# Token lists from one-hot products, expert rows scattered to token order, and moments on ACT in an encoder layer with 32 experts

## The chip, the core and the metric

The kernel runs on one core of a Trainium2 chip. Its time is device microseconds of one execution, and a kernel's time is the median of several. The engines are PE (matrix products), DVE (VectorE), ACT (ScalarE), POOL (GpSimd) and SP (which issues DMAs only). Each follows its own queue of instructions in order; semaphores tie them together.

## What is computed

One layer of an encoder for 1024 prompt tokens, 32 sample tokens and 16 meta tokens of width 1024, in float32. The attention part does not change. What matters here is the end of the layer:

```python
mix = (sigmoid(ga) * (oa @ w_oa) + sigmoid(gb) * (ob @ w_ob)) @ w_out
h = layer_norm(ALPHA * x + mix, ln1_g, ln1_b)
g_sel = argmax(h @ w_rg + b_rg)                       # 1 of 4 groups
top_v, top_i = top_k(e_logits[rows, g_sel], 2)        # 2 of 8 experts in it
gate = softmax(top_v) * softmax(g_logits)[g_sel]
f = sum over the 2 experts of gate * (silu(h @ w_gate[e]) * (h @ w_up[e])) @ w_down[e]
y = layer_norm(ALPHA * h + f, ln2_g, ln2_b)
```

There are 32 experts of inner width 512. A token's two rows are computed in blocks of 128 rows of one expert; here 40 blocks.

## The kernel before

`build` writes the queues of the five engines out by hand. Products are made in three passes over a high part and a low part of each operand: ACT rounds the high part, DVE subtracts it to get the low part, PE multiplies. `link` on DVE makes an operation's successor wait for it.

**Out-projection, norm and router.** The 1056 tokens are nine tiles, `NTL` = 9, eight of 128 rows and one of 32. For tile t, PE makes 48 products of 512 columns (L828 to L830), in the middle of them (k = 7) it transposes the normed rows of tile t-1 (`turn_rows`), and behind them it makes the router's logits of tile t-1 (`route_logits`, L802) and the places of tile t-2 (`route_places`, L811, L812). DVE adds the residual and takes the statistics (`norm1`, L1457; `stats`), then chooses group and experts of tile t-1 (`route`, L1467 to L1499) and reads its places (`place`). POOL makes 1/sigma (`rstd`), ACT normalises (L1099), POOL multiplies by the gain (L1702) and adds the bias (L1719), which gives `h_done`; SP writes the rows to `h_rows`.

**Lists of tokens.** A token's place in its expert's list is the number of tokens before it that chose the expert. Per tile POOL writes token numbers with two indirect DMAs of single elements into `tok_table` in device memory (`enter`, L1709). Behind the last tile the table is read back (L1725), turned by PE (L844) and copied to `tokens` (L1567). Meanwhile DVE counts blocks, makes their running sum in steps of doubling distance (L1540, L1541), and works out a table of blocks (L1548 to L1561), which gives `plan`.

**Experts.** For block b POOL gathers 128 rows (`fetch`), PE transposes them (L852), multiplies by gate and up halves (L874 to L876), transposes the hidden rows (L858) and multiplies by the down matrix (L890 to L892). Each expert's weights are six loads of 1 MB (L421). ACT drains a finished block to `yb` (`drain_y`, L1133) and writes it by a plain DMA to `y_rows`, block after block. Rows of `y_rows` beyond the 32nd block are filled before that, near 312 us, by one 8 MB write. In the first expert DVE makes the low parts of gate and up (8 pieces), then of the first rows (`rest_x(0)`), then of the down matrix (4 pieces). After block 0 it works out where each token's rows lie (`ydest`, L1631 to L1641).

**Tail.** For tile t POOL gathers each token's two rows with two indirect DMAs into `yg` (`collect`, L1773; 18 of them, five buffers). ACT scales the first (`scale_y`, L1206), DVE adds the second (L1659) and the residual (L1661), takes the statistics, POOL makes 1/sigma (L1695, L1698), ACT normalises (L1099), POOL multiplies by the gain (L1702), DVE adds the bias (`shift2`, L1653), SP writes. The queues in the tail are:

```python
ACT:  scale_y(0); for t: scale_y(t + 1); normalise(t)
DVE:  for t: two additions of t; stats(t); shift2(t - 1)
POOL: collect(0..3); for t: rstd(t); gain(t); collect(t + 4)
```

## Time and profile before

| | us |
|---|---|
| median of three runs | 1818.17 (1817.80 to 1828.08) |
| profiled execution, as a run | 1827.15 |
| its span | 1825.4 |
| PE busy | 1634.4 (90%) |
| DVE busy | 1139.5 (62%) |
| ACT busy | 870.8 (48%) |
| POOL busy | 259.8 (14%) |

Rows give a start and a duration in microseconds from the span's start, the engine, the line of the kernel, the operation, and out<-in by names. `x8` is a merged group of eight. What stands in brackets is the engine's idle time before it and what ended that. A product's duration overlaps the next one's, so that the distance between starts is what one costs. All durations are of the one profiled execution.

### The profile page before, as it was taken

To read this page: it belongs to the slowest core of one execution; us is meant where nothing else is said; L and a number is where in the kernel's file an instruction comes from. 1 tells how busy PE (TensorE), PEld (TensorE's weight loads), DVE (VectorE), ACT (ScalarE), POOL (GpSimd) and SP (SyncE) were. 2 spreads that over 40 slices of the span, in tenths; PEclk is the share of its full clock that TensorE was granted. 3 is DMA by queue.
4 is the path that set the end of the run, shared out by engine and by line. 5 is a ranking of instruction groups with operands and counts; after the bars stand their busy time and mean duration, and the time that the engine had idled before them with its cause. 6 is when DMAs were issued, how large, how long until landed. Compare 5 with 4: busy or idle time off the path is not lost. (4 is left out here: it accounts for less than half of the span.)

```text
span 1825.4 us, 27916 instructions
## 1 busy us (share of the span) xinstructions
PE 1634.4 (90%) x9539; PEld 1374.9 (75%) x9540; DVE 1139.5 (62%) x1815; ACT 870.8 (48%) x1354; POOL 259.8 (14%) x282
## 2 busy tenths in 40 slices
PE   8999999988979999978992999999999999999900
PEld 8988888666669999976871778887777887777700
DVE  3466564788752222225888684468886666888856
ACT  3134444666641111113223584467885565878822
POOL 0000000000000000002553111112111111121156
PEclk9999999799889999999995999999999999999955
DMA  4101001600001111114215886769997587999853
GB/s 183 53 24 36 24 24 73 242 1 2 1 36 35 63 40 34 57 56 159 81 50 167 314 330 215 266 251 402 389 406 260 201 332 291 381 401 398 335 173 123
DMA packets 60303, 315.37 MB, mean 173 GB/s; under 512 B 7553, under 2 KB 8337, under 8 KB 35665
## 3 DMA queue, kind: packets, MB, share of 16 engines
q1 hardware_dynamic: 45536, 263.26, 38.0%
q0 software_dynamic: 8944, 30.31, 5.1%
q10 hardware_dynamic: 5760, 20.97, 2.8%
q8 instruction: 40, 0.66, 0.2%
q14 instruction: 23, 0.18, 0.0%
HBM read 271.86 MB, written 42.66 MB: 172 GB/s over the span
## 5 line engine op out<-in xcount | busy, mean ns | idle before, releaser
L1574 DVE TENSOR_TENSOR we_lo<-we_raw,we_hi 128x1024 fp32r<-128x1024 f32 x384 | 449.0, 1218 | 53.7 <-ACT we_hi L1142 53.7
L1142 ACT ACTIVATE we_hi<-we_raw 128x1024 fp32r<-128x1024 f32 x384 | 377.8, 1048 | 71.9 <-issue 42.2
L874 PE MATMUL ps<-we_hi,xb_hi 128*128 128x512 f32 x640 | 257.8, 403 | 5.8 <-DVE we_lo L1574 3.7
L876 PE MATMUL ps<-we_hi,xb_lo 128*128 128x512 f32 x640 | 251.6, 393 | 0.0
L875 PE MATMUL ps<-we_lo,xb_hi 128*128 128x512 f32 x640 | 251.2, 393 | 0.0
L456 PE MATMUL ps<-xT_hi,win_hi 128*128 128x358 f32 (+1 forms) x432 | 145.2, 336 | 8.3 <-DVE win_lo L1234 8.3
L874 PEld LDWEIGHTS ps<-we_hi,xb_hi 128*128 128x128 f32 x640 | 121.1, 189 | 41.1 <-DVE we_lo L1574 13.3
L457 PE MATMUL ps<-xT_lo,win_hi 128*128 128x358 f32 (+1 forms) x432 | 141.3, 327 | 0.0
L876 PEld LDWEIGHTS ps<-we_hi,xb_lo 128*128 128x128 f32 x640 | 121.0, 189 | 26.8
L458 PE MATMUL ps<-xT_hi,win_lo 128*128 128x358 f32 (+1 forms) x432 | 141.0, 326 | 0.0
L875 PEld LDWEIGHTS ps<-we_lo,xb_hi 128*128 128x128 f32 x640 | 121.3, 189 | 23.0
L890 PE MATMUL ps<-we_hi,hb_hi 128*128 128x512 f32 x320 | 136.2, 426 | 0.1
L772 PE MATMUL ps<-xT_hi,wmix_hi 128*128 128x352 f32 x384 | 126.6, 330 | 6.6 <-DVE wmix_lo L1395 6.6
L1731 POOL TENSOR_TENSOR tick<-const 1x1 f32<-1x1 f32 x82 | 43.8, 535 | 614.6 <-PE ps L852 578.4
L892 PE MATMUL ps<-we_hi,hb_lo 128*128 128x512 f32 x320 | 126.5, 395 | 0.0
L891 PE MATMUL ps<-we_lo,hb_hi 128*128 128x512 f32 x320 | 126.1, 394 | 0.0
L773 PE MATMUL ps<-xT_lo,wmix_hi 128*128 128x352 f32 x384 | 124.9, 325 | 0.0
L774 PE MATMUL ps<-xT_hi,wmix_lo 128*128 128x352 f32 x384 | 124.8, 325 | 0.0
L1582 DVE TENSOR_TENSOR hid<-sg,ps 128x256 f32<-128x256 f32 x80 | 33.4, 418 | 102.7 <-ACT sg L1146 102.7
L456 PEld LDWEIGHTS ps<-xT_hi,win_hi 128*128 128x128 f32 x432 | 81.7, 189 | 9.2 <-DVE win_lo L1234 8.0
L918 ACT ACTIVATE U<-ps 128x358 f32<-128x358 f32 (+1 forms) x54 | 25.3, 469 | 121.9 <-PE ps L458 121.5
L457 PEld LDWEIGHTS ps<-xT_lo,win_hi 128*128 128x128 f32 x432 | 81.8, 189 | 0.4
(308 smaller groups left out, 3217.4 us busy)
## 6 DMA issues: line engine op xcount, KB each, us to landing
we_raw<-w_moe SPq DMA_DIRECT2D x192, 1024.0 KB, 7.9
y_rows<-yb ACTq DMA_DIRECT2D x40, 512.0 KB, 7.9
wmix_raw<-w_mix SPq DMA_DIRECT2D x24, 512.0 KB, 3.4
win_raw<-w_u SPq DMA_DIRECT2D x18, 512.0 KB, 3.4
y_rows<-U SPq DMA_DIRECT2D x1, 8192.0 KB, 33.6
xT_raw<-xT SPq DMA_DIRECT2D x8, 536.0 KB, 8.3
kvb<-U SPq DMA_DIRECT2D x1, 4224.0 KB, 13.3
wout_raw<-w_out SPq DMA_DIRECT2D x8, 512.0 KB, 11.2
```

The source lines that it names most:

```text
L456: pe.matmul(o, whi[n][:, kk, :], xh[:, kk, a:b], start=kk == 0, stop=False)
L457: pe.matmul(o, whi[n][:, kk, :], xl[:, kk, a:b], start=False, stop=False)
L458: return pe.matmul(o, wlo[n][:, kk, :], xh[:, kk, a:b], start=False, stop=kk == KD - 1)
L772: pe.matmul(o, ghi[n][:, k, :], hi, start=first, stop=False)
L874: pe.matmul(o, xb_hi[:, k, :], e_hi[half][:, c], start=k == 0, stop=False)
L875: pe.matmul(o, xb_hi[:, k, :], e_lo[half][:, c], start=False, stop=False)
L876: last = pe.matmul(o, xb_lo[:, k, :], e_hi[half][:, c], start=False, stop=k == KD - 1)
L890: pe.matmul(o, hb_hi[:, k, :], e_hi[2][:, cols], start=k == 0, stop=False)
L891: pe.matmul(o, hb_hi[:, k, :], e_lo[2][:, cols], start=False, stop=False)
L892: last = pe.matmul(o, hb_lo[:, k, :], e_hi[2][:, cols], start=False, stop=k == 3)
L1142: act.activation(e_hi[n][:, c], e_raw[n][:, c], ACT.Copy).then_inc(s("e_hi"), 1)
L1574: dve.tensor_tensor(e_lo[n][:, c], e_raw[n][:, c], as_f32(e_hi[n][:, c]), ALU.subtract).then_inc(s("e_split"), 1)
```

## The change

Lists: a token's two choices become two one-hot tiles on DVE (`mark`: one marks the slot in a list of 128, the other carries the token's number at its expert's column), and PE multiplies them (`fill_tokens`), 18 products that add up to the table in PSUM. `tok_table`, its zeros, its 18 element scatters, its reading back and its transposes go. The choice of experts (`route`), the places and the weights are made for batches of 4, 3 and 2 tiles instead of single ones, with reductions and comparisons instead of max and index search. The running sum over experts is one scan. The table of blocks now stands behind `tokens` in DVE's queue.

Experts: a finished block is scattered by POOL (`give`) to `y_rows` in token order, a token's two rows side by side; unused slots go to spare rows. The 8 MB fill and `ydest` go. For the first expert the low parts come in the order down, gate, up, and the rows behind all of them.

Tail: SP loads whole tiles (1 MB, seven buffers). DVE makes two additions with both weights (divided by ALPHA), ACT makes sum and sum of squares (`moments`), POOL makes 1/sigma out of them (`rstd2`).

```diff
-YB = 5
+YB = 7
+BATCH = [(0, 4), (4, 7), (7, NTL)]
+RING = 4
@@ sync, after the experts
+            sp.wait_ge(s("y_sent"), 16 * nb)
+            def load_y(t):
+                M = rows_of(t)
+                sp.dma_start(yg[t % YB][0:M, :, :], y_rows[2 * P * t:2 * P * t + 2 * M, :].rearrange("(p k) d -> p k d", k=2)
+                             ).then_inc(s(f"y_got{t % YB}"), 16)
@@ tensor, out-projection
+            def route_places(b):
+                t0, t1 = BATCH[b]
+                o = ps[:, 6, PLACES:PLACES + NE * (t1 - t0)]
+                pe.wait_ge(s("r_chosen"), b + 1)
...
+            def fill_tokens(n0, n1):
+                for n in range(n0, n1):
+                    M = rows_of(n // 2)
+                    pe.wait_ge(s("r_onehot"), n + 1)
+                    pe.matmul(ps[:, 7, 0:NCOL], at_slot[n % RING][0:M, :], at_col[n % RING][0:M, :], start=n == 0,
+                              stop=n == 2 * NTL - 1, skip_group_check=True).then_inc(s("r_filled"), 1)
...
+                    elif k == 3 and t in (6, 7):
+                        fill_tokens(4 * (t - 6), 4 * (t - 5))
+                    elif k == 4 and t in (5, 8):
+                        route_places((t - 5) // 3)
                     elif k == 7:
                         turn_rows(t - 1)
...
-                if t >= 2:
-                    route_places(t - 2)
+            fill_tokens(8, 12)
             turn_rows(NTL - 1)
+            fill_tokens(12, 14)
             route_logits(NTL - 1)
...
+            route_places(2)
+            pe.matmul(ps[:, 0, 0:NE], ones, seen[3][:], start=True, stop=True).then_inc(s("r_count"), 1)
+            fill_tokens(14, 18)
@@ scalar
-                act.wait_ge(s("rows_out"), 16 * (NTL - 1) + 16 * done)
+                act.wait_ge(s("give_step"), 2 * done - 1)
...
-                act.dma_start(y_rows[bass.ds(P * (done - 1), P), :], yb[:]).then_inc(s("rows_out"), 16)
...
-            for n in range(3):
+            for n in (2, 0, 1):
                 round_third(n, 0)
...
+            def moments(t):
+                M, v, f = rows_of(t), mv[t % 2], yg[t % YB]
+                act.wait_ge(s("y_sum"), t + 1)
+                act.activation(f[0:M, 1, :], f[0:M, 0, :], ACT.Copy, accum_out=v[0:M, 0:1]).then_inc(s("y_tot"), 1)
+                act.wait_ge(s("y_tot"), t + 1)
+                act.activation(v[0:M, 1:2], v[0:M, 0:1], ACT.Copy, scale=-1.0 / D).then_inc(s("y_mean"), 1)
+                act.wait_ge(s("y_mean"), t + 1)
+                act.activation(f[0:M, 1, :], f[0:M, 0, :], ACT.Square, bias=v[0:M, 1:2], accum_out=v[0:M, 2:3]
+                               ).then_inc(s("y_var"), 1)
-            scale_y(0)
+            moments(0)
             for t in range(NTL):
                 if t + 1 < NTL:
-                    scale_y(t + 1)
-                normalise(NTL + t, rows_of(t), yg[t % YB][0][0:rows_of(t), :])
+                    moments(t + 1)
+                normalise(NTL + t, rows_of(t), t % 2, yg[t % YB][0:rows_of(t), 0, :])
@@ vector
+            def mark(n0, n1):
+                for n in range(n0, n1):
+                    t, k, M = n // 2, n % 2, rows_of(n // 2)
+                    if n >= RING:
+                        dve.wait_ge(s("r_filled"), n - RING + 1)
+                    dve.tensor_tensor(at_slot[n % RING][0:M, :], count[0:M, 0:P],
+                                      slot[0:M, t, k:k + 1].to_broadcast([M, P]), ALU.is_equal)
+                    dve.scalar_tensor_tensor(out=at_col[n % RING][0:M, :], in0=count[0:M, :],
+                                             scalar=colx[0:M, t, k:k + 1],
+                                             in1=rank[0:M, t, k:k + 1].to_broadcast([M, NCOL]),
+                                             op0=ALU.is_equal, op1=ALU.mult).then_inc(s("r_onehot"), 1)
...
+                if t in (5, 8):
+                    place((t - 5) // 3)
                 norm1(t)
                 if t:
-                    route(t - 1)
-            route(NTL - 1)
-            place(NTL - 1)
+                    take_logits(t - 1)
+                if t in (4, 7):
+                    route((t - 4) // 3)
+                if t in (5, 8):
+                    mark(*((0, 4) if t == 5 else (8, 14)))
+                    weights((t - 5) // 3)
+                if t == 6:
+                    mark(4, 8)
+            take_logits(NTL - 1)
+            route(2)
+            place(2)
+            mark(14, 18)
...
+            rest_third(2, 0)
             rest_third(0, 0)
             rest_third(1, 0)
             rest_x(0)
-            rest_third(2, 0)
...
             for t in range(NTL):
-                M, n = rows_of(t), t % YB
-                f = yg[n][0][0:M, :]
-                dve.wait_ge(s("c_scaled"), t + 1)
...
+                dve.wait_ge(s(f"y_got{t % YB}"), 16 * (t // YB) + 16)
+                link(dve.scalar_tensor_tensor(out=f, in0=f, scalar=prow[0:M, t, 0:1], in1=hkeep[0:M, t, :],
                                               op0=ALU.mult, op1=ALU.add))
...
-                stats(NTL + t, M, f)
+                dve.scalar_tensor_tensor(out=f, in0=y[0:M, 1, :], scalar=prow[0:M, t, 1:2], in1=f, op0=ALU.mult,
+                                         op1=ALU.add).then_inc(s("y_sum"), 1)
                 if t:
                     shift2(t - 1)
             shift2(NTL - 1)
@@ gpsimd
+            def give(done):
+                column = pool.value_load(blk_i[0:1, 1, bass.ds(done - 1, 1)], min_val=0, max_val=NE * NTL - 1)
+                pool.tensor_copy(idx[:, 1:2], dest[:, bass.ds(column, 1)]).then_inc(s("idx_out"), 1)
+                pool.wait_ge(s("idx_out"), done)
+                pool.wait_ge(s("y_read"), 2 * done)
+                settle(2 * done - 1)
+                pool.indirect_dma_start(out=y_rows, out_offset=bass.IndirectOffsetOnAxis(ap=idx[:, 1:2], axis=0),
+                                        in_=yb[:], in_offset=None).then_inc(s("y_sent"), 16)
+                pool.wait_ge(s("y_sent"), 16 * done)
+                settle(2 * done)
...
+            rstd2(0)
             for t in range(NTL):
-                M = rows_of(t)
-                rstd(NTL + t, M)
-                gain(NTL + t, yg[t % YB][0][0:M, :], g2[0:M, :])
-                if t + YB - 1 < NTL:
-                    collect(t + YB - 1)
+                if t + 1 < NTL:
+                    rstd2(t + 1)
+                gain(NTL + t, yg[t % YB][0:rows_of(t), 0, :], g2[0:rows_of(t), :])
```

## Rows read from the trace of the kernel before

**Rows 1.** Busy time by stretch (columns: stretch, length, busy us of each engine, granted clock, DMA share, GB/s)
```profile
840.70:952.80 112.10, 110.24 (x587) 89.44 (x585) 91.79 (x247) 27.25 (x52) 59.08 (x44) 1.00 0.19 68
1000.00:1738.00 738.00, 733.87 (x3360) 583.50 (x3360) 543.60 (x630) 496.31 (x690) 115.47 (x157) 0.99 0.84 320
```

**Rows 2.** The chain of work that ended last, in the tail (start, us, what)
```profile
1738.17 1.09 ACT yb L1133 x2
...
1744.15 5.25 DMA yg<-y_rows,ydest
1749.42 1.16 ACT yg L1206
...
1758.94 2.35 POOL yg L1702
...
1767.07 2.34 POOL yg L1702
...
1818.69 1.21 DVE on L1653
```

**Rows 3.** Timeline of DVE in the tail (start, us, engine, line, operation)
```profile
1761.33 1.22 DVE L1653 TENSOR_TENSOR on<-yg,b 128x1024 f32<-128x1024 f32 x1 [1.83 <-POOL yg L1702]
...
1763.78 1.24 DVE L1661 SCALAR_TENSOR_TENSOR yg<-hkeep,yg 128x1024 f32<-128x1024 f32 x1
```

**Rows 4.** Timelines of PE, DVE and POOL, one tile of the out-projection
```profile
896.13 1.94 PE L802 MATMUL ps<-wr,hT 128*128 128x36 f32 x16
...
896.33 1.22 DVE L1457 SCALAR_TENSOR_TENSOR hkeep<-xn,ps 128x1024 f32<-128x1024 f32 x1 [0.52 <-PE ps L830]
...
901.78 2.40 POOL L1702 TENSOR_TENSOR hkeep<-hkeep,g 128x1024 f32<-128x1024 f32 x1 [1.36 <-ACT hkeep L1099]
904.26 2.40 POOL L1719 TENSOR_TENSOR hkeep<-hkeep,b 128x1024 f32<-128x1024 f32 x1
```

**Rows 5.** Groups by line and shape, ACT and PE (busy us, mean ns, idle before)
```profile
L1142 ACT ACTIVATE we_hi<-we_raw 128x1024 fp32r<-128x1024 f32 x384 | 377.8, 1048 | 71.9 <-issue 42.2 <-ACT yb L1133 17.5 <-DMA we_raw<-w_moe 12.1
...
L1099 ACT ACTIVATE yg<-yg,mv 128x1024 f32<-128x1024 f32 x8 | 9.9, 1240 | 39.4 <-POOL mv L1698 39.4
...
L487 PE MATMUL ps<-U,const 128*128 128x358 f32 x20 | 6.8, 463 | 0.0
```

**Rows 6.** DMA queues from 1640 to 1680, and the landings of L421 from 1022 to 1040
```profile
q0 software_dynamic: 288, 1.05, 7.9%
q10 hardware_dynamic: 288, 1.05, 6.4%
...
DMA to landing us min/median/max: 4.8/4.8/4.9
```

**Rows 7.** Timelines of DVE and POOL where they meet
```profile
847.16 2.58 DVE L1438 TENSOR_TENSOR ms_lo<-mT,ms_hi 128x1024 fp32r<-128x1024 f32 x1 [3.27 <-ACT ms_hi L1084]
...
860.30 2.07 DVE L1486 TENSOR_SCALAR exk<-rt 128x2 f32<-128x2 f32 x1
862.41 2.72 DVE L1488 TENSOR_SCALAR onehot<-const,exk 128x32 f32<-128x32 f32 x2
...
859.96 2.38 POOL L1702 TENSOR_TENSOR hkeep<-hkeep,g 128x1024 f32<-128x1024 f32 x1 [1.36 <-ACT hkeep L1099]
```

**Rows 8.** Timeline of PE around its wait at the second expert
```profile
1023.95 0.50 PE L874 MATMUL ps<-we_hi,xb_hi 128*128 128x512 f32 x1 [3.73 <-DVE we_lo L1574]
...
1025.38 0.63 PE L876 MATMUL ps<-we_hi,xb_lo 128*128 128x512 f32 x1
```

**Rows 9.** Timelines of DVE and PE from the last tile to the first expert
```profile
952.85 1.21 DVE L1457 SCALAR_TENSOR_TENSOR hkeep<-xn,ps 32x1024 f32<-32x1024 f32 x1 [1.95 <-PE ps L830]
...
983.80 0.17 DVE L1561 TENSOR_SCALAR blk_i<-blk 1x49 int32<-1x49 f32 x1
...
988.21 9.16 DVE L1574 TENSOR_TENSOR we_lo<-we_raw,we_hi 128x1024 fp32r<-128x1024 f32 x8
...
999.93 0.80 PE L874 MATMUL ps<-we_hi,xb_hi 128*128 128x512 f32 x1 [2.01 <-DVE xb_lo L1588]
```

More of the change, by code:

```diff
@@ L256, in build @@
         assert r.at <= work
-        tab_i = r.take("tab_i", [TABR, 3, P], I32)
-        tab_f = r.take("tab_f", [TABR, 3, P])
-        tokens = r.take("tokens", [P, NE * NTL], I32)
+        tokens = r.take("tokens", [P, NCOL], I32)
+        ring_at = r.at
+        at_col = [r.take(f"at_col{n}", [P, NCOL]) for n in range(RING)]
+        count = r.take("count", [P, NCOL])
+        seen = [r.take(f"seen{n}", [P, NE]) for n in range(len(BATCH) + 1)]
         assert r.at <= work
@@ L290, in build @@
         last_blk = r.take("last_blk", [1, NE], I32)
[L291 to L293 removed]
+        rank = r.take("rank", [P, NTL, 2])
+        spare = r.take("spare", [P, 1])
         scratch_end = r.at
@@ L800, in route_logits @@
                     pe.wait_ge(s("r_read"), t)
+                done = sum(t >= t1 for _, t1 in BATCH)
+                if done:
+                    pe.wait_ge(s("r_loc"), done)
                 for k in range(KD):
@@ L1501, in place @@
[L1501 to L1513 removed]
+                dve.tensor_tensor(lg[0:M, t, :], ps[0:M, 6, 0:NR], rbias[0:M, :], ALU.add).then_inc(s("r_read"), 1)
@@ new lines, in weights @@
+            def weights(b):
+                t0, t1 = BATCH[b]
+                t = slice(t0, t1)
+                dve.wait_ge(s("r_exp"), 2 * b + 2)
+                link(dve.tensor_reduce(gsum[:, t, :], gexp[:, t, :], AX.X, ALU.add))
+                link(dve.scalar_tensor_tensor(out=eden[:, t, :], in0=second[:, t, :], scalar=1.0, in1=gsum[:, t, :],
+                                              op0=ALU.add, op1=ALU.mult))
+                link(dve.tensor_scalar(eden[:, t, :], eden[:, t, :], ALPHA, None, ALU.mult))
+                link(dve.reciprocal(prow[:, t, 0:1], eden[:, t, :]))
+                link(dve.tensor_tensor(prow[:, t, 1:2], prow[:, t, 0:1], second[:, t, :], ALU.mult))
@@ L1730, in step @@
                 pool.wait_ge(s("pool_step"), count)
-                pool.tensor_tensor(tick[:], zero[0:1, :], zero[0:1, :], ALU.add).then_inc(s("pool_step"), 1)
+                pool.tensor_tensor(tick[:, 0:1], zero[0:1, :], zero[0:1, :], ALU.add).then_inc(s("pool_step"), 1)
             def fetch(b, first):
@@ L1739, in fetch @@
                     step(2 * b)
-                pool.tensor_copy(idx[:], tokens[:, 0:1] if first else tokens[:, bass.ds(column, 1)]
+                pool.tensor_copy(idx[:, 0:1], tokens[:, 0:1] if first else tokens[:, bass.ds(column, 1)]
                                  ).then_inc(s("idx_set"), 1)
@@ L1746, in fetch, with settle @@
                                         ).then_inc(s("x_got"), 16)
+            def settle(count):
+                pool.wait_ge(s("give_step"), count)
+                pool.tensor_tensor(tick[:, 1:2], zero[0:1, :], zero[0:1, :], ALU.add).then_inc(s("give_step"), 1)
+            def give(done):
[8 more added lines that the diff above has]
+                settle(2 * done)
             def more_blocks(e, b):
@@ L1752, in more_blocks @@
                         fetch(more + 1, False)
-            pool.wait_ge(s("tokens"), 2)
+                        give(more)
+            pool.wait_ge(s("tokens"), 1)
             fetch(0, True)
```

356 lines of the change are left out of this document (182 added, 174 removed).

## Prediction

> **What bounds the kernel now.** I read the busy time by stage first, then the timeline of each stage that the diff touches. The stages are: the out-projection with the first norm and the router (840.7 to 952.8), its end (952.8 to 973), the plan of the blocks (973 to 1000), the experts (1000 to 1738) and the tail (1738 to 1825.4). Through the experts PE is busy 733.87 of 738 us [rows 1], so nothing done beside it there is worth anything. PE also fills the out-projection, 110.24 of 112.1 us [rows 1]. In the other three stages, 134.6 us together, PE waits for chains over the other engines, and there the change works.
>
> The tail is paced by POOL [rows 2]: its gain multiply starts at 1758.94 and again at 1767.07, 8.13 us apart, because two gathers, two small operations, ACT's normalise and the multiply (2.35) follow one another. From the first landed row (1749.42) to the end of the last addition (1818.69 + 1.21) are 70.5 us.
>
> In the out-projection a tile takes 14.1 us. Call D0 the start of DVE's residual addition; in [rows 4] D0 = 896.33. The statistics are done by D0 + 3.1, POOL multiplies by the gain from D0 + 5.45 to 7.85 and adds the bias from D0 + 7.93 to 10.33.
>
> **Change in the tail.** The 18 gathers are replaced by whole-tile loads, and POOL's gathers leave the 8.13 us cycle. But look at who waits for whom. DVE's queue is now: sum(0), sum(1), shift2(0), sum(2), shift2(1), and shift2(t-1) waits for gain(t-1). ACT's queue is moments(0), moments(1), normalise(0), moments(2), normalise(1): normalise(t) stands behind moments(t+1), which waits for sum(t+1), which stands behind shift2(t-1). So gain(t-1), shift2(t-1), sum(t+1), moments(t+1), normalise(t), gain(t) is one closed chain. Before, what stood ahead of normalise(t) was scale_y(t+1), which needs the gathered rows alone. The sum around the new chain:
> - DVE, shift2 and two weighted additions, 1761.33 to 1765.02 [rows 3]: 3.69.
> - ACT, a copy that accumulates (1.05, as the same shape in [rows 5], plus the accumulator's read 0.19), a one-column scale 0.19, the square 1.05 + 0.19, with three hand-overs: 2.8.
> - normalise 1.24 [rows 5]; POOL's three small operations, under 1.3 together, lie beside it.
> - gain 2.35 [rows 2], and 0.2 of hand-overs.
> This is 10.3 us against 8.13. The first gain ends 11.9 us after the first landing in either order (before: 1749.42 to 1761.29; after: two sums 5.1, a second moments until 8.2, normalise, gain). Then seven cycles of 10.3, the last gain 2.4 and the last shift 1.2: 87.6 against 70.5, **+17**. The bounds are +13 (hand-overs at nothing, moments 2.3) and +25 (POOL's small operations twice as long, 2.5 instead of 1.3, which outlasts normalise by 1.2 a cycle).
>
> The way to the first landing: before, 1738.17 (yb leaves PSUM) to 1749.42 = 11.3. After: 1.1 drain, 0.8 for the tick and the issue, a scatter that no row shows (at most the 5.25 of a gather [rows 2], at least half of it; I take 4.5, as it is posted like a gather), then a 1 MB load at 4.8 as in the lightly loaded stretch [rows 6]: 11.2. **0**, bounds -2 and +2.
>
> **Change in the out-projection.** Removed: the places of seven tiles on PE, 0.45 each (4 records of 0.11), -3.2. Added: 8 one-hot products of 288 columns; a 358-column product of this type is two records of at most 0.46 [rows 5], so some 0.5 each, +4.0, and the places of two batches, 16 records of 0.11 as the router's (the 16 of [rows 4] take 1.77 until the next begins), +1.8. DVE's counting tables before the first norm add about 0.5. Work: **+3**.
>
> The waits weigh more. Batch 0 (tiles 0 to 3) is routed by DVE behind norm1(4), and PE wants its result at k = 4 of tile 5: behind logits(3) (1.77) and 24 products of 0.227, that is D0 + 7.2. DVE begins at D0 + 3.3 with 22 linked operations. By shape (0.16 to 0.20 for up to 32 elements, 0.28 for 128, plus 0.035 between two) they take 5.3: ready at D0 + 8.6 if nothing stops them. Something does. POOL's two passes lie exactly there. [rows 7]: a DVE operation with a pointer scalar on 2 elements takes 2.07 us and ends with POOL's multiply; the next starts with POOL's addition and ends with it. A plain 1024-element tensor_tensor with both inputs in SBUF, usually 1.22, takes 2.58 across POOL's first multiply. Operations that read PSUM or have one input and a constant pass freely. Of the 22, 15 read two SBUF operands. Eleven are over by D0 + 5.8; one slips between POOL's passes; the rest run from 10.4 and end at D0 + 13.1. PE waits 5.9 us, and the same for batch 1 in tile 8.
>
> The trace's two kinds of stalled operation do not include small tensor_tensor ones. The Trainium skill, SBUF — State Buffer, section "Who interferes with whom", says that any DVE instruction with two SBUF inputs contends with a GpSimd instruction reading SBUF, and that the second to issue fully blocks. By it these stall as in my sum; without it each batch waits 1.4 instead of 5.9. It speaks against this change, and the 2.58 row agrees.
>
> Marks: per mark a 128-column comparison (0.28) and a 288-column one with two inputs (0.44), 0.79 with spacing. Three fit before POOL's multiply, the fourth waits until D0 + 11.1; PE, at k = 3, is there at D0 + 5.8 and spends 1.5 on the first three. It waits 3.9, in tiles 6 and 7. Waits: 2 x 5.9 + 2 x 3.9 = **+19.6**.
>
> Clock. [rows 8]: after an idle 3.73 PE runs a few products at full rate, then eight at 0.43 instead of 0.23 (1.2 instead of 2.4 GHz), 1.6 us lost. After the idle 1.9 at 851 the granted clock stays 1.00 over the stage [rows 1]. Four waits of 3.9 or more: **+6.4**, bounds 0 and 8.
>
> **From the last tile to the first expert.** With D0 = 952.85 [rows 9], token lists are ready when DVE goes on to the low parts, 988.2 = D0 + 35.4, and PE starts the experts at 999.93 = D0 + 47.1. After: the last marks of batch 1 stand behind POOL again (D0 + 12.5); PE, at 1.2 GHz, fills, transposes and gives logits by 16.1; route(2), 24 operations, 5.2; place(2) 1.6 after a PE step of 1.1; four marks 3.2; block counts with one scan 1.1; token lists 0.9: D0 + 29.2, six microseconds earlier. But the block table (975.7 to the last row of it at 983.80, 8.3 us) ran before while the list went to memory and back, and now comes behind the lists: D0 + 37.5. DVE's order then puts all 12 low parts (1.15 each, [rows 9]: eight in 9.16) ahead of the first rows; before, eight. 37.5 + 13.8 + 1.3 = D0 + 52.6. **+5.5**, bounds +2 and +8. The lists' earlier arrival buys nothing. After block 0 DVE works out row addresses for 3.9 us while PE waits 3.73 [rows 8]; they shrink to some 2.4: **-1.5**.
>
> **Experts.** Scatters replace plain writes, 40 of 0.5 MB. Bounds: a software-queue packet costs 175 ns (7.9% of 16 engines in 40 us for 288) against 142 (6.4%) [rows 6]. DMA is 1.00 busy there, so at worst 0.3 us for each of some 30 blocks, +9; below, nothing. ACT no longer waits on its own DMA issue, but PE does not wait for that. Loads land in 8 to 9 us and no PE wait ends on one, so I take **0**. The 8 MB fill near 312 us is removed; only SP waited for it: 0.
>
> **Sum.** 17 + 0 + 3 + 19.6 + 6.4 + 5.5 - 1.5 + 0 = +50. It is made against the profiled execution, span 1825.4 (1827.15 as a run); the runs' median is 1818.17, and the difference is added to it: **1868**.
>
> **Rivals.**
> - Small operations slip past POOL: batches wait 1.4 each, marks nothing, no clock loss, the tokens stage +3. 17 + 3 + 2.8 + 3 - 1.5 = +24: 1842. For it: no row has a small tensor_tensor stalled. Against: the 2.58 row.
> - The scatters fill the DMA queues (1.00 busy): PE then waits on loads in rows of single-block experts, 1868 + 9 = 1877. Against: margin of landed loads.
> - Not slower: the tail's chain does not close, because the sums run ahead, and ACT's 4.1 us a tile paces it: 11.9 + 8 x 4.1 + 1.2 = 46 instead of 70.5, -24.6; with the light waits above, -17: 1801. It decides once sum(2) starts before gain(0) has ended; the queue order as written forbids it, and only a misreading of it would allow this.
> - The change's earlier lists and shorter waits make up for the light variant's work, with a cycle of 9.6: about +14, 1832.
>
> Chances: forecast 0.50, small operations slip past 0.23, DMA 0.10, the fourth 0.10, not slower 0.07. About 1% (18 us) is what a measurement can tell from no change. Faster by over 1% takes the last case with more luck: 0.05; within 1%: 0.12; slower: 0.83. Range 1836 to 1886: it holds the first three cases, whose own bounds are 1840 to 1884.
>
> **What would show it.** In the tail: POOL's gains 10.3 us apart, DVE's sum(t+1) starting only after shift2(t-1). In the out-projection: PE waits of 4 to 6 us in tiles 5, 6, 7 and 8, ended by DVE's seen and at_col; DVE operations of some 2.4 us that end with POOL's multiply or addition. Before the experts: DVE going through 12 low parts while PE waits, tokens ready earlier and not used. In the experts: blocks of 17.9 and 18.5 us as before. I am wrong if gains come 4 us apart, if the batches' operations stay under 0.3 us beside POOL, or if blocks grow.

## The result, and the profile after

The changed kernel takes 1860.93 us in the median of four runs (1858.07 to 1865.41); the kernel before took 1821.04 beside it (1817.8 to 1828.08). The ratio is 1.0215, 95% interval 1.0184 to 1.0245: slower by 2.1%, 39.9 us, and the whole interval lies above 1. The profiled execution has a span of 1860.2 us against 1825.4, a difference of 34.8.

I cut both profiled executions at the same five places. "Tile 0" and "tile 8" are the starts of DVE's residual addition of the first and of the last tile, "first expert" is PE's first product of the experts, "last yb" the last copy of yb out of PSUM.

| stage (us) | before | after | difference | predicted |
|---|---|---|---|---|
| start to tile 0 | 840.7 | 830.8 | -9.9 | 0 |
| tile 0 to tile 8 | 112.1 | 131.0 | +18.9 | +29 |
| tile 8 to the first expert | 47.1 | 56.4 | +9.3 | +5.5 |
| first expert to last yb | 738.8 | 741.6 | +2.8 | -1.5 |
| last yb to the end | 86.7 | 100.4 | +13.7 | +17 |

**By stage.** Busy time by stretch of the changed kernel (columns as in [rows 1]): the out-projection from tile 0 on, the way to the first expert, and the experts.

```profile
830.78:961.83 131.05, 118.35 (x595) 94.07 (x593) 70.89 (x147) 24.84 (x33) 48.13 (x32) 0.95 0.16 58
961.83:1018.17 56.34, 17.68 (x75) 11.78 (x74) 44.61 (x98) 16.46 (x22) 25.16 (x11) 0.55 0.32 124
1018.17:1759.00 740.83, 727.94 (x3360) 587.13 (x3360) 541.00 (x620) 492.99 (x690) 237.74 (x314) 0.99 0.83 319
```

PE did nearly the same work as in [rows 1] (595 products against 587, 3360 against 3360), but in the out-projection it was busy 118.35 of 131.05 us and not 110.24 of 112.10, at a granted clock of 0.95 instead of 1.00. POOL's busy time in the experts doubled, 237.74 against 115.47: it now sends the scatters too.

**Who waited.** Waits of PE over the same 930 us (us in total, times, longest).

```profile
PE ps L889 <- DMA xg<-h_rows,idx: 18.8, 7, 7.9
PE ps L911 <- DVE xb_lo L1700: 14.1, 1, 14.1
PE ps L836 <- DVE seen L1562: 10.8, 2, 5.7
...
PE ps L836 <- DVE seen L1564: 5.8, 1, 5.8
```

L836 is the places of a batch, L911 the first product of an expert, L889 the transposes of gathered rows. The new waits are on seen and, unforeseen, on xg: 7.9 of the 18.8 us on xg stand before the first block, where the kernel before waits 8.2, and the other 10.9, in six places, are new. The 14.1 us on xb_lo were 2.01 before [rows 9].

**The tail.** Timelines of POOL, DVE and ACT (start, us, engine, line, operation, and in brackets the idle time before it and who ended it).

```profile
1778.54 2.34 POOL L1804 TENSOR_TENSOR yg<-yg,g 128x1024 f32<-128x1024 f32 x1
...
1788.56 2.34 POOL L1804 TENSOR_TENSOR yg<-yg,g 128x1024 f32<-128x1024 f32 x1
...
1780.92 1.22 DVE L1758 TENSOR_TENSOR on<-yg,b 128x1024 f32<-128x1024 f32 x1 [6.27 <-POOL yg L1804]
1782.06 1.28 DVE L1764 SCALAR_TENSOR_TENSOR yg<-yg,prow,hkeep 128x1024 f32<-128x1024 f32 x1
1783.37 1.28 DVE L1766 SCALAR_TENSOR_TENSOR yg<-yg,prow 128x1024 f32<-128x1024 f32 x1
...
1784.69 1.06 ACT L1240 ACTIVATE yg<-yg 128x1024 f32<-128x1024 f32 x1 [6.22 <-DVE yg L1766]
...
1787.25 1.23 ACT L1136 ACTIVATE yg<-yg,mv 128x1024 f32<-128x1024 f32 x1
```

Read it in a circle. The gain begins at 1778.54 and ends at 1780.9; only then does DVE shift (1780.92), add twice (1782.06, 1783.37); ACT's copy starts with the end of the second sum (1784.69), its normalise at 1787.25, and the next gain at 1788.56. The period is 10.02 us, where [rows 2] had 8.13. POOL's two gathers are gone from the circle, and DVE and ACT's moments have come in.

**A batch of the router beside POOL.** Timelines of DVE, POOL and PE, tile 4 to 5.

```profile
891.27 2.33 DVE L1515 SCALAR_TENSOR_TENSOR em<-ed,falling 128x32 f32<-128x32 f32 x1
893.63 0.19 DVE L1516 TENSOR_REDUCE erank<-em 128x4 f32<-128x32 f32 x1
893.85 2.16 DVE L1542 TENSOR_TENSOR eoh<-falling,erank 128x32 f32<-128x32 f32 x1
...
891.15 2.39 POOL L1804 TENSOR_TENSOR hkeep<-hkeep,g 128x1024 f32<-128x1024 f32 x1 [1.36 <-ACT hkeep L1136]
893.62 2.34 POOL L1812 TENSOR_TENSOR hkeep<-hkeep,b 128x1024 f32<-128x1024 f32 x1
...
898.79 0.79 PE L836 MATMUL ps<-chosen,const 128*128 128x128 f32 x2 [5.79 <-DVE seen L1564]
```

POOL's gain takes 2.39 us from 891.15. A DVE operation of 32 columns with two SBUF inputs, normally 0.19, begins at 891.27 and ends just behind it, 2.33 later; one with a single input passes in 0.19; the next with two inputs ends with POOL's addition, after 2.16. PE waits 5.79 us for the end of this list.

**The last tile and the low parts.** Timelines of POOL and DVE, tile 8 to the first expert.

```profile
965.02 4.22 POOL L1797 TENSOR_TENSOR mv<-mv,const 32x1 f32<-32x1 f32 x1 [15.35 <-DVE mv L1490]
...
1004.67 12.30 POOL L1818 TENSOR_TENSOR tick<-const 1x1 f32<-1x1 f32 x1 [6.04 <-PE ps L889]
...
965.17 0.50 DVE L1597 SCALAR_TENSOR_TENSOR at_col<-count,colx,rank 128x288 f32<-128x288 f32 x1
...
1003.23 13.70 DVE L1686 TENSOR_TENSOR we_lo<-we_raw,we_hi 128x1024 fp32r<-128x1024 f32 x12
```

Here DVE keeps POOL out. A power on 32 numbers takes POOL 4.22 us while DVE's marks follow one another without a pause, and a one-element addition (tick) takes 12.30 us while DVE goes through its twelve low parts. It is not so beside every row of marks: in tiles 5 and 6, beside four marks of the same shapes, POOL's power on 128 numbers takes 0.63 us and its gain 2.51 and 2.50.

### The profile page after: what moved, and what is told of

Read it like the earlier page. It is cut to its first block, busy times and chain, and to the rows that moved or that the text cites. A ratio compares the mean times of both kernels' runs of the same rounds, so it can differ in the third digit from the quotient of the medians.

```text
span 1860.2 us, 28167 instructions
## 1 busy us (share of the span) xinstructions
PE 1636.0 (88%) x9558; PEld 1381.4 (74%) x9559; DVE 1109.4 (60%) x1669; ACT 877.8 (47%) x1369; POOL 353.5 (19%) x413
## 4 chain that ended last, share of the span: by engine, by line
PE 53%; DVE 7%; issue 6%; POOL 4%; DMA 2%; ACT 2%; POOLq 1%; SPq 0%; DVEq 0%; ACTq 0%
PE ps L911 6%; PE ps L913 6%; PE ps L912 6%; PE ps L792 5%; PE ps L793 5%; PE ps L794 5%; PE ps L927 3%; PE ps L929 3%; PE ps L928 3%; PE ps L889 2%; PE ps L870 1%; PE ps L871 1%; PE ps L872 1%; DMA xg<-h_rows,idx 1%; POOL yg L1804 1%
## 5 line engine op out<-in xcount | busy, mean ns | idle before, releaser
L911 PE MATMUL ps<-we_hi,xb_hi 128*128 128x512 f32 x640 | 256.7, 401 | 16.1 <-DVE xb_lo L1700 14.1
L911 PEld LDWEIGHTS ps<-we_hi,xb_hi 128*128 128x128 f32 x640 | 120.6, 188 | 47.7 <-DVE xb_lo L1700 14.5
```

The lines of the kernel that those rows point to most:

```text
L911: pe.matmul(o, xb_hi[:, k, :], e_hi[half][:, c], start=k == 0, stop=False)
```

## The experiments

All are the changed kernel with the edit named, except one. Each was profiled; where a ratio is given, it comes from several executions beside as many of the kernel before. In this table are the five stages of every profiled execution, cut as above.

| kernel | to tile 0 | tiles | to expert | experts | rest | span | median of runs, ratio to before |
|---|---|---|---|---|---|---|---|
| before | 840.7 | 112.1 | 47.1 | 738.8 | 86.7 | 1825.4 | 1821.04 (beside after) |
| before_again | 833.6 | 112.1 | 46.4 | 738.3 | 86.6 | 1817.1 | 1818.94 (one run) |
| after | 830.8 | 131.0 | 56.4 | 741.6 | 100.4 | 1860.2 | 1860.93, 1.0215 |
| tail_two | 835.1 | 131.0 | 56.4 | 741.2 | 72.5 | 1836.2 | 1835.37, 1.0068 |
| parts_late | 837.7 | 131.7 | 47.3 | 744.3 | 100.5 | 1861.5 | 1859.78, 1.0191 |
| give_free | 837.0 | 130.9 | 56.4 | 732.6 | 99.9 | 1856.8 | 1855.22, 1.0168 |
| fill_back | 828.0 | 131.6 | 56.4 | 734.2 | 100.2 | 1850.4 | 1857.57, 1.0194 |
| places_k7 | 832.4 | 118.7 | 56.2 | 747.5 | 100.4 | 1855.2 | 1842.93, 1.0120 |
| pool_skip | 830.5 | 120.7 | 56.4 | 731.9 | 100.3 | 1839.8 | 1841.62 (one run) |
| pow_first | 843.6 | 130.9 | 54.7 | 749.2 | 100.4 | 1878.8 | 1880.77 (one run) |
| all_four | 843.4 | 118.7 | 47.3 | 732.5 | 71.8 | 1813.7 | 1812.83, 0.9945 |
| all_five | 832.2 | 118.8 | 45.6 | 733.5 | 71.8 | 1801.9 | 1809.88, 0.9921 |
| gain_dve | 832.8 | 118.8 | 45.6 | 732.6 | 59.5 | 1789.3 | 1791.65, 0.9845 |

Three of the columns repeat within 1 us wherever the code is the same. Two do not: the start (828.0 to 843.6, identical code in all eleven kernels with the change up to there but for the fill) and the experts (731.9 to 749.2). So I read an edit's effect in its own stage, and the totals only as a check.

### The closed chain of the tail: tail_two

```diff
-                if t:
-                    shift2(t - 1)
+                if t >= 2:
+                    shift2(t - 2)
+            shift2(NTL - 2)
             shift2(NTL - 1)
```

> The changed kernel, but DVE adds the last bias of tile t-2 behind the sums of tile t (it was tile t-1). Theory, the closed chain: in the changed kernel POOL's gains start 10.02 us apart because shift, sums, moments, normalise and gain follow one another once per tile. With this edit the same chain goes round once in two tiles, 5.0 us per tile; DVE's 3.7 and POOL's 2.35 cannot overlap if the two lock each other out, which would make it 6.1. So the gains are 5.0 to 6.1 us apart and the time falls by 7 x 4 to 7 x 5 = 28 to 35 us, to 0.981 to 0.985 of the changed kernel. Rival, the loads of whole tiles or the stores of y pace the tail: the gains stay about 10 us apart and the time within 4 us.

The tail went from 100.4 to 72.5 us, -27.9, and the ratio from 1.0215 to 1.0068 (1.0040 to 1.0097). POOL's timeline in the tail of tail_two:

```profile
1789.49 2.34 POOL L1805 TENSOR_TENSOR yg<-yg,g 128x1024 f32<-128x1024 f32 x1
1792.25 0.88 POOL L1878 TENSOR_SCALAR mv<-mv 128x1 f32<-128x1 f32 x1 [0.42 <-ACT yg L1244]
1793.22 1.47 POOL L1881 TENSOR_TENSOR mv<-mv,const 128x1 f32<-128x1 f32 x1
...
1795.61 2.34 POOL L1805 TENSOR_TENSOR yg<-yg,g 128x1024 f32<-128x1024 f32 x1
```

The gains are 6.12 us apart, as expected for the case in which DVE's 3.7 and POOL's 2.35 exclude each other (6.1). POOL's three small operations now take 0.88, 1.47 and 0.88 instead of 0.19, 0.55 and 0.19, where they fall beside DVE's shift and sums. The chain is shown to be what paced the changed kernel's tail. The rival, transfers, is refuted.

### DVE and POOL in each other's way: pool_skip

```diff
+                if n in (4, 7):
+                    x, g = x[0:1, 0:1], g[0:1, 0:1]
                 pool.tensor_tensor(x, x, g, ALU.mult).then_inc(s("gained"), 1)
...
-                pool.tensor_tensor(h, h, b1[0:M, :], ALU.add).then_inc(s("h_done"), 1)
+                w = 1 if t in (4, 7) else D
+                pool.tensor_tensor(h[:, 0:w], h[:, 0:w], b1[0:M, 0:w], ALU.add).then_inc(s("h_done"), 1)
```

> The changed kernel, but in tiles 4 and 7 alone POOL multiplies by the gain and adds the bias of the first norm on a narrow piece only (one element, and one column), so these tiles' rows lack them: this part is left out. Theory, POOL's two passes hold DVE's small operations with two inputs: without them no operation of DVE's route takes over 0.3 us in tiles 4 and 7, the route takes some 5.3 us instead of 9.8, and PE's waits for seen in tiles 5 and 8 fall from 5.79 and 5.16 to about 1.3 us. Rival, the wait is the number and the hand-overs of the small operations themselves: the waits stay over 4 us.

The nine tiles took 120.7 us instead of 131.0. DVE's timeline of pool_skip at the same place as above, and PE's two waits:

```profile
891.00 0.19 DVE L1515 SCALAR_TENSOR_TENSOR em<-ed,falling 128x32 f32<-128x32 f32 x1
...
891.44 0.19 DVE L1542 TENSOR_TENSOR eoh<-falling,erank 128x32 f32<-128x32 f32 x1
...
894.41 0.49 PE L836 MATMUL ps<-chosen,const 128*128 128x128 f32 x2 [1.68 <-DVE seen L1564]
...
943.63 0.46 PE L836 MATMUL ps<-chosen,const 128*128 128x96 f32 x2 [1.48 <-DVE seen L1562]
```

The two operations that took 2.33 and 2.16 take 0.19. PE waits 1.68 and 1.48 us and not 5.79 and 5.16: 7.8 us less. The other 2.5 us go with the clock (0.99 over the stretch against 0.95); no run has one without the other. The number of small operations is not the cause; POOL beside them is.

### PE takes up the places later: places_k7

```diff
-                    elif k == 4 and t in (5, 8):
-                        route_places((t - 5) // 3)
                     elif k == 7:
+                        if t in (5, 8):
+                            route_places((t - 5) // 3)
                         turn_rows(t - 1)
```

> The changed kernel, but PE takes up the places of a batch three steps of the contraction later in its tile (at k = 7 instead of k = 4, in tiles 5 and 8). Theory, PE is held by a result that is late by a fixed time: in the changed kernel it waits 5.79 and 5.16 us there for DVE's seen. Three steps are 18 products of 0.227 = 4.1 us of other work, so the waits shrink to 1.7 and 1.1 us, PE's clock stays at its upper level behind them, and the nine tiles take 131.0 - 8.2 - up to 3 for the clock = 120 to 123 us. Rival, the wait moves on: DVE's places and the residual addition of the same tile come later by the same 4.1 us, and the nine tiles stay at 131 us.

PE's timeline of places_k7, the two places:

```profile
900.46 0.49 PE L836 MATMUL ps<-chosen,const 128*128 128x128 f32 x2 [1.78 <-DVE seen L1564]
...
947.62 0.46 PE L836 MATMUL ps<-chosen,const 128*128 128x96 f32 x2 [1.08 <-DVE seen L1562]
```

The waits are 1.78 and 1.08 us as worked out, and the nine tiles take 118.7 us, a little less than expected: 8.1 from the waits and 4.2 from the clock, which is now 1.00. The median fell by some 18 us, ratio 1.0120 (1.0092 to 1.0147), more than this stage gives (12.3); the rest I put down to the two stages that wander, which these four executions (1837.63 to 1857.02) can't show.

### The low parts ahead of the first rows: parts_late

```diff
-            rest_third(2, 0)
             rest_third(0, 0)
-            rest_third(1, 0)
             rest_x(0)
+            rest_third(1, 0)
             hidden(0, 0, True)
+            rest_third(2, 0, range(2))
             rest_h(0, 0)
+            rest_third(2, 0, range(2, 4))
             hidden(1, 0, True)
```

> The changed kernel, but before the first expert DVE makes only four of the twelve low parts of the weights ahead of the first rows; the other eight come behind them. Theory, the low parts hold the first product: 8 x 1.14 = 9.1 us are off the way, PE's first expert product moves from 56.3 to about 47.2 us after the residual addition of the last tile, and the time falls by 9 us. Rival, block 1 pays it back: POOL's one-element operation ahead of block 1's gather is still held by DVE, and DVE's later low parts come late for block 0's own second half; then PE waits inside block 0 and less than 4 us of the time are left.

The stage from tile 8 to the first expert fell from 56.4 to 47.3, the 9.1 us that were expected. Timeline of POOL in parts_late:

```profile
1012.26 3.22 POOL L1819 TENSOR_TENSOR tick<-const 1x1 f32<-1x1 f32 x1 [6.04 <-PE ps L889]
```

The tick, 12.30 us behind twelve low parts, takes 3.22 behind four, and ends with them in both: it is DVE's row of low parts that keeps it out. PE's wait on xb_lo falls from 14.1 us to 5.1. The total can't confirm the 9 us: the ratio is 1.0191 with an interval of 1.0139 to 1.0243, and in the profile the experts took 2.7 us more. PE's waits on we_lo are the same 1.9, so block 0 did not pay it back; 2.6 of the 2.7 are waits on xg (13.5 against 10.9), below.

### POOL's wait for its own scatter: give_free

```diff
@@ scalar, before a block is drained to yb
-                act.wait_ge(s("give_step"), 2 * done - 1)
+                act.wait_ge(s("y_sent"), 16 * done)
@@ gpsimd
             pool.wait_ge(s("dests"), 1)
+            pool.tensor_copy(idx[:, 1:2], dest[:, 0:1]).then_inc(s("idx_out"), 1)
+            pool.wait_ge(s("idx_out"), 1)
+            settle(1)
+            pool.indirect_dma_start(out=y_rows, out_offset=bass.IndirectOffsetOnAxis(ap=idx[:, 1:2], axis=0),
+                                    in_=hkeep[:, 0, :], in_offset=None).then_inc(s("y_sent"), 16)
...
+                pool.wait_ge(s("y_sent"), 16 * done)
                 pool.tensor_copy(idx[:, 1:2], dest[:, bass.ds(column, 1)]).then_inc(s("idx_out"), 1)
...
-                pool.wait_ge(s("y_sent"), 16 * done)
-                settle(2 * done)
```

> The changed kernel, but POOL no longer waits for a scatter to land before it goes on to the next gather; it waits for it only before the next scatter (one more scatter of the same size runs once at the start, so that the count can be waited for). Theory, POOL's loop paces runs of one-block experts: in the changed kernel the loop takes 19.7 to 20.2 us there against PE's 18.5. Without the wait PE no longer waits for gathered rows after the first block (it waited 18.8 us in 7 places, 7.9 of them before the first block), and the stretch from the first expert product to the last (740.8 us) falls to 736 or 737: the time falls by 4 to 5 us. Rival, the transfers themselves are late because the scatters load the queues: PE's waits for gathered rows stay and so does the time, within 1 us.

First what the changed kernel shows: the longest of its waits in the experts, and POOL in its chain of work in a run of one-block experts.

```profile
POOL tick L1838 <- DMA y_rows<-yb,idx: 242.8, 39, 9.9
```

```profile
1284.34 2.03 POOL y_rows L1847
1286.37 9.13 issue
1304.98 1.81 POOL y_rows L1847
```

After each scatter POOL waits for it to land, 242.8 us in 39 waits, and the next gather stands behind it. Two scatters are 20.64 us apart (1284.34 to 1304.98), and from 1292 on five blocks of PE take 19.05 to 20.15; in give_free PE takes 18.16 for such a block. PE's waits on xg in give_free, over the whole stretch:

```profile
PE ps L889 <- DMA xg<-h_rows,idx: 7.9, 1, 7.9
```

That is the wait of the first block; the other 10.9 us, in 6 places, are gone. The experts take 732.6 us, and again 732.5, 733.5 and 732.6 in the three kernels that have this edit with others. The seven profiles of the changed kernel's way of waiting are 731.9, 734.2, 741.2, 741.6, 744.3, 747.5 and 749.2, 741.4 in the mean. The rival, that the transfers themselves are late, is refuted: the scatters are as many and as large in give_free, and PE's waits are gone. I had expected 4 to 5 us of the one profile; it gave 9.0. The ratio, 1.0168 (1.0119 to 1.0216), is too wide to show it alone.

The 9.0 us are less than what the wait costs, for the edit has a price of its own. ACT now drains the first block only when the extra scatter has landed (6.2 us), the next low parts come late, and PE waits 3.4 us on we_lo in that block. To leave this out I take the distances between PE's transposes of one block's rows and of the next, without the first distance. The other 38 add up to 701.0 us in the changed kernel and to 686.7 in give_free (686.4 to 686.7 in the four kernels with the edit). So the wait costs 14.3 us in this profile. In the seven profiles with it the sum is 690.9 to 707.7, 699.8 in the mean: it costs about 4 to 21 us, 13 on average. What decides where in this range one execution falls is open.

The same sum is 694.2 in the kernel before (694.0 in before_again), 7.5 more than in give_free. So something in the change saved 7.5 us, and the stage's small +2.8 hides it. In the kernel before 22 of the 38 distances are near 18.5 us, and in give_free these are 18.1 to 18.2. The kernel before has this wait of PE's weight load (from 1023 to 1738), which the changed one has not:

```profile
PEld ps L858 <- DVE hid L1582: 10.9, 30, 0.5
```

L858 is the transposes of the hidden rows. In 22 of 40 blocks the step from the last product to these transposes took 0.34 to 0.44 us in the kernel before; it is 0.23 or 0.24 in all blocks of the changed one. A likely source is ACT, which idled 17.5 us behind its drain of yb, where it issued the plain write, before it went on to the high parts [rows 5]; it issues no write now, and this idle time is gone. That was read from the traces; no run takes it apart.

### The ten microseconds at the start: fill_back and before_again

```diff
+            sp.dma_start(y_rows[0:2048, :].rearrange("(b p) d -> p b d", p=P),
+                         U[:, C_KB:C_KB + 1, 0:D].to_broadcast([P, 16, D])).then_inc(s("stored"), 16)
...
-            sp.wait_ge(s("stored"), 16)
+            sp.wait_ge(s("stored"), 32)
```

> The changed kernel with the 8 MB fill of y_rows put back behind the store of kvb, as in the kernel before. Profiled, the changed kernel was 9.95 us ahead of the kernel before at the residual addition of tile 0 (830.78 against 840.73), and TensorE was granted 0.50 of its clock from 325 to 338 us in the kernel before, during the fill, and 0.94 to 1.00 in the changed one. Theory, the fill holds the clock down: with it TensorE is at 0.50 until about 338 us again and the addition of tile 0 moves back by 5 to 10 us; the time grows by as much. Rival, the clock falls by chance in one execution and not in another: the fill changes nothing, the time is within 2 us of the changed kernel's ratio of 1.0215.

> The kernel before, unchanged, for a second profile. Theory, the start of tile 0 moves by chance with TensorE's clock in the 200 us after 320: five profiles of the changed kernel and its variants, alike up to there, put the residual addition of tile 0 at 828.0, 830.8, 835.1, 837.0 and 837.7 us, against 840.73 in the one profile of the kernel before. Then this one lies between 826 and 842, and its later stages repeat within 1 us: tiles 112.1, to the first expert 47.1, experts 738, rest 87. Rival, the kernel before is later there for a reason of its own: 840 to 842 again.

Busy time by stretch (the last three columns are the granted clock, the DMA share and GB/s). The kernel before:

```profile
325.00:330.00 5.00, 5.00 (x32) 3.25 (x32) 3.29 (x6) 2.67 (x5) 0.00 (x0) 0.50 1.02 409
330.00:335.00 5.00, 5.00 (x30) 3.57 (x32) 2.45 (x5) 2.64 (x5) 0.00 (x0) 0.50 1.03 410
```

fill_back, with the fill as well:

```profile
330.00:335.00 5.00, 4.86 (x50) 3.43 (x49) 4.93 (x9) 3.85 (x6) 0.00 (x0) 1.00 1.01 401
```

all_four, without it:

```profile
330.00:340.00 10.00, 10.00 (x58) 6.67 (x56) 5.27 (x10) 4.06 (x6) 0.00 (x0) 0.50 0.01 2
```

With the fill back (DMA share 1.01 at 401 GB/s) TensorE is granted 1.00, and tile 0 comes at 828.0, the earliest of all. Without it (DMA share 0.01) all_four is granted 0.50 until 340 and has tile 0 at 843.4, nearly the latest. The kernel before had tile 0 at 840.7 in one execution and at 833.6 in the next. So the theory of the fill falls: how long the clock stays at its lower level (1.2 GHz of 2.4) behind the same wait of 2.88 us, which ends at 317.4 in fill_back and 318.2 in all_four, changes from one execution to the next, and so does the clock behind later waits of this stretch. The -9.9 us of the first table are within this chance, and by the other four stages the change costs 44.7 us in its profile.

### POOL's power in the last tile: pow_first

```diff
                 if t in (5, 8):
+                    if t == 8:
+                        dve.wait_ge(s("rstd"), 2 * NTL)
                     mark(*((0, 4) if t == 5 else (8, 14)))
```

> The changed kernel, but in the last tile DVE waits for POOL's power and product of the first norm before it begins its marks. Theory, DVE's marks, which follow one another with no pause, keep a waiting POOL operation out until DVE stops: in the changed kernel the power took 4.22 us on 32 partitions (0.55 in other tiles), from 965.02, as long as DVE's six marks ran. With the wait it takes 0.55; POOL's gain, ready some 2.7 us after the power began, then stands before marks still running and comes in when they pause, so the last tile's rows are ready 1.4 to 3.7 us earlier and the stretch from the last residual addition to the first expert product falls from 56.3 to 52.6 to 54.9 us. Rival, the time of the power is POOL's own on a short tile, or the fills behind it pace the stage: it stays 4.2, or the stretch stays at 56.3 within 0.5.

POOL's timeline in pow_first:

```profile
977.70 0.54 POOL L1799 TENSOR_TENSOR mv<-mv,const 32x1 f32<-32x1 f32 x1 [15.32 <-DVE mv L1490]
```

The power takes 0.54 and the stage 54.7 us, 1.7 less than 56.4, near the lower end of what was expected. That this execution has a span of 1878.8 comes from the two wandering stages (843.6 and 749.2).

### The edits together: all_four, all_five, gain_dve

all_four has the edits of tail_two, parts_late, give_free and places_k7. all_five adds that of pow_first. gain_dve adds this one, and takes the gain from POOL's loop:

```diff
                 M, n = rows_of(t), t % 2
-                dve.wait_ge(s("gained"), NTL + t + 1)
+                x = yg[t % YB][0:M, 0, :]
+                dve.wait_ge(s("normed"), NTL + t + 1)
+                link(dve.tensor_tensor(x, x, g2[0:M, :], ALU.mult))
...
-            rstd2(0)
             for t in range(NTL):
-                if t + 1 < NTL:
-                    rstd2(t + 1)
-                gain(NTL + t, yg[t % YB][0:rows_of(t), 0, :], g2[0:rows_of(t), :])
+                rstd2(t)
```

> The changed kernel with four edits together: shift of tile t-2 in the tail, eight low parts behind the first rows, POOL not waiting for its scatter, places at k = 7. Measured alone the first three gave, in their stages, 27.9 us in the tail, 9.1 before the first expert and 9.0 in the experts (741.6 to 732.6; chance is some 3 to 7 of it); the fourth is expected at 8 to 11. If they add up, the changed kernel's 1861 falls by 50 to 57 to 1804 to 1811, 0.991 to 0.995 of the kernel before. Rival, they overlap (the experts' gain and the low parts' are one, or the late places push the last tile): 1815 to 1825, no better than before.

> The four edits together with the wait of DVE for POOL's power in the last tile. If the wait gives 1.4 to 3.7 us, the stage up to the first expert product goes from the 47.2 us of the four edits to 43.5 to 45.8, and the ratio to the kernel before from 0.9945 to 0.9925 to 0.9937, which the interval may not resolve. Rival, the block table and the low parts behind it take it up: 47.2 again.

> The five edits, and the second norm's gain moved from POOL to DVE. Theory, DVE's operations with two inputs and POOL's passes exclude one another: with the shift two tiles behind, a tile takes 6.12 us in the tail, which is DVE's 3.7 plus POOL's 2.35. On DVE the gain takes 1.2 to 1.3, so a tile takes 3.7 + 1.3 = 5.0 if POOL's three small operations (3.3 us beside DVE) fit into the two tiles of lag, and the tail falls from 71.8 by 8 x 1.1 + 1.1 = some 10 us, to 62. Rival, the small operations are kept out by a DVE that no longer pauses, as in the low parts before the first expert (a one-element operation took 12.30 us there): 6 us a tile or more, and no gain.

The four edits add up stage by stage (118.7, 47.3, 732.5, 71.8, each the value of the single edit within 0.7). The median, 1812.83, is 2 us over the upper end that I had given, with a ratio of 0.9945 (0.9925 to 0.9966). all_five brings the stage before the experts to 45.6 and 0.9921 (0.9894 to 0.9949), which the intervals do not separate from all_four. gain_dve takes 1791.65 us, ratio 0.9845 (0.9804 to 0.9886): it beats both kernels, by 1.5% the one before. Its DVE in the tail:

```profile
1748.59 1.23 DVE L1760 TENSOR_TENSOR yg<-yg,g 128x1024 f32<-128x1024 f32 x1 [2.02 <-ACT yg L1136]
...
1753.51 1.22 DVE L1760 TENSOR_TENSOR yg<-yg,g 128x1024 f32<-128x1024 f32 x1
...
1751.19 1.13 POOL L1887 TENSOR_SCALAR mv<-mv 128x1 f32<-128x1 f32 x1 [2.72 <-ACT yg L1244]
1752.40 1.59 POOL L1890 TENSOR_TENSOR mv<-mv,const 128x1 f32<-128x1 f32 x1
1754.08 0.70 POOL L1893 TENSOR_TENSOR mv<-mv 128x1 f32<-128x1 f32 x1
```

The gains are 4.92 us apart, four DVE operations and nothing between them, and still POOL's small ones are let in, behind one or two DVE operations each (1.13, 1.59, 0.70). The tail falls from 71.8 to 59.5, 12.3 us against the 10 expected.

## Why the prediction was right, and where its terms were not

The sign, the size and the mechanisms of the two largest terms held: slower, by the closed chain in the tail and by the places held beside POOL, +50 predicted against +39.9 between the medians. Two terms failed, the marks and the experts, and that the total came out near is in part luck. By terms:

- **Tail, +17.** The chain closed as its queue order said, and tail_two opened it. The cycle was 10.02 us for 10.3: the hand-overs were smaller. From the first landing (1769.40) to the end of the last shift (1855.4) are 86.0 us against 87.6 predicted and 70.5 before. The way to the first landing, put at 0, was 1.1 shorter: the scatter landed in 3.5 us where I took 4.5. What stands behind the last shift was 0.7 shorter (4.8 against 5.5). Together +13.7.
- **Out-projection, work +3.** 131.05 less the two waits (10.95) and the clock's part is 115.5 against 112.1: +3.4.
- **Places, 2 x 5.9.** 5.79 and 5.16, and pool_skip shows the cause. The trace has it as it was worked out, with D0 = 885.73: held from D0 + 5.5, one operation with a single input between POOL's passes, the rest from D0 + 10.3 to D0 + 13.0. This is the step that I weighed with the Trainium skill, SBUF — State Buffer, section "Who interferes with whom"; pool_skip agrees with its rule for DVE instructions with two SBUF inputs (0.19 us without POOL, 2.33 and 2.16 with it), and the rival in which small operations slip past fell.
- **Marks, 2 x 3.9.** This step failed: 0 in tiles 6 and 7. I took 0.79 us a mark, from durations and a pause between operations, so that only three fitted before POOL's gain. The marks are not linked, so they overlap: the next begins 0.20 or 0.43 after the last, 0.63 a mark, and POOL's gain came in behind the fourth. Two unlinked operations cost the distance of their starts, and not the sum of their durations. What stood behind POOL instead was a weight of the router (2.12), for which nobody waits.

```profile
911.34 0.28 DVE L1595 TENSOR_TENSOR at_slot<-count,slot 128x128 f32<-128x128 f32 x1
911.54 0.51 DVE L1597 SCALAR_TENSOR_TENSOR at_col<-count,colx,rank 128x288 f32<-128x288 f32 x1
911.97 0.28 DVE L1595 TENSOR_TENSOR at_slot<-count,slot 128x128 f32<-128x128 f32 x1
...
914.06 2.12 DVE L1608 SCALAR_TENSOR_TENSOR eden<-second,gsum 128x4 f32<-128x4 f32 x1
```

- **Clock, +6.4.** It fell only behind the two waits that were there: 0.70 of full over 898.7 to 905.0 and 0.57 over 951.8 to 958.0, which is 6.3 x 0.30 + 6.2 x 0.43 = 4.6 us. It is more for each wait (1.9 and 2.7) than the 1.6 that the prediction took from the wait of 3.73 [rows 8], but there are two waits and not four.
- **To the first expert, +5.5.** +9.3. The block table and the twelve low parts took what I had given them (8.1 and 13.7 us for 8.3 and 13.8), and parts_late took 9.1 us back. But token lists were ready at D0 + 33.3, and not at D0 + 29.2: 1.7 us of it is POOL's power behind the marks (pow_first), the rest, the last four fills at the lower clock among it (eight records, 4.5 us), was read and not tested.
- **After block 0, -1.5.** PE waited 1.85 us instead of 3.73: -1.9. The granted clock behind it stayed at 1.00, where it was 0.76 over the 7 us from 1023 before, and that block took 19.94 us instead of 23.47: -3.5 in all.
- **Experts, 0.** This step failed too, twice, and the two errors nearly cancel. POOL's wait for its own scatter cost 14.3 us in the profile, 13 on average (give_free). I looked at what a scatter costs the queues and at how early loads land, and not at what POOL's queue does while it waits for the scatter: the next gather stands behind it. That was the question to be asked of every added wait, and it was asked in the other stages only. And 7.5 us were saved where the prediction had excluded a gain, because PE is busy 733.87 of 738 us and "PE does not wait for" ACT's issue: the kernel before has 10.9 us of waits of PE's weight load for hid, which the busy share does not show. The DMA rival had the right place (runs of one-block experts) and, with 9 us, much of the size, but it had PE wait for loads of weights on full queues, and PE waits for gathered rows behind POOL.

The misses in part cancel. In the profile the out-projection was 10.1 us and the tail 3.3 cheaper than predicted, the way to the first expert 3.8 and the experts 4.3 dearer, and the start gave 9.9 by chance: 50 - 13.4 + 8.1 - 9.9 = 34.8.

## What to carry to other kernels

When an operation leaves a paced loop, write down the loop that is left with every engine's queue order: here normalise(t) behind moments(t+1) behind shift(t-1) made one ring of four engines' work, and one step more of lag took 28 us off it. Every wait that is put into a queue (here POOL's for its own scatter) costs nothing only as long as what is queued behind it, the next gather, has slack for it. A busy share of 99% does not mean that nothing is to be had there: compare the distance from block to block (18.5 and 18.16 us here), which holds the small hand-overs too. Where DVE and POOL both work on SBUF with two inputs, add their times up instead of laying them side by side, and move a pass to the faster of the two even if it looks busier.

## What the runs showed of the hardware that I had not expected

- The exclusion works in both directions, and can keep POOL out for a whole row of DVE operations. Beside unlinked operations with two SBUF inputs POOL took 4.22 us for a power that takes 0.54, and 12.30 us for a one-element addition behind twelve low parts, 3.22 behind four. Where one of DVE's operations in two waits for the last (the tail of tail_two and gain_dve), POOL gets in after one or two of them, mostly 0.7 to 1.6 us. What decides it is open: beside four unlinked marks POOL's power on 128 partitions took 0.63 us in tiles 5 and 6, and in pow_first its gain came in between unlinked marks (2.43, and two of DVE's operations took 2.60 and 2.43). The operations that were kept out have 32 partitions and 1; no run separates that from the rest. The Trainium skill, in the section named above, has the second to issue wait until the first instruction has finished; the 4.22 and 12.30 us are longer than any one DVE instruction beside them (0.50 and 1.22), so that here the wait was as long as the row.
- The granted clock of TensorE was back at its upper level (2.4 GHz) after the same wait of 2.88 us, near 318 us, before 330 us in one execution (fill_back) and only after 340 in another (all_four), with the same work on TensorE, and tile 0 came anywhere from 828.0 to 843.6. A difference of 10 us between two single profiles of this kernel, in that stretch, says nothing.
